# The last two expert places of a mixture-of-experts loop: results kept on the chip, and stored rows gathered one place sooner

### What does this kernel compute?

```python
def routed_moe(tokens, ...):       # written out in short
    # each token goes to its two chosen experts e, with weights row_w
    hid = jax.nn.silu(xblk @ w_gate[e]) * (xblk @ w_up[e])
    y = hid @ w_down[e]
    out = jnp.zeros((n_tok + 1, d_), F32).at[row_tok].add(y * row_w[:, None])
```

### What was edited?

Places 13 and 14 swap sizes: place 13 has 96 rows, place 14 has 64. Place 14 is no longer stored: its result goes to rows 0 to 63 of `y_slots` and place 15's to rows 64 to 127. Four matmuls of 64 rows begin the spreading with place 14's result before the last down projection, and place 15's matmuls complete them; four more matmuls take both at once. The matmuls that kept the clock up are gone. The gathers of stored rows begin when place 13 has been stored, the eighth behind the fetch for the next pass; VectorE adds four of them ahead of place 15's hidden product and four behind its turning.

```diff
-LAST_FIVE = [MIDDLE, NARROW, MIDDLE, NARROW, MIDDLE]
+LAST_FIVE = [MIDDLE, NARROW, MIDDLE, MIDDLE, NARROW]
...
-N_ROWS = sum(KINDS[:15])
+N_ROWS = sum(KINDS[:14])
...
+                    if final:
+                        for n in range(4):
+                            pe.wait_ge(sem(f"moe0_taken{n}"), wide_it + 2)
+                            last = pe.matmul(banks_mem[:, n], silu_g[0:64, 1, n // 2 * P:(n // 2 + 1) * P],
+                                             y_slots[0:64, n % 2], start=True, stop=False)
                     whole = start_job("dn0", it)
...
                         for n in range(8):
                             t, a = n // 2, n % 2
-                            rows = slice(64 * a, 64 * a + 64)
-                            if n == 4:
-                                keep_clock(5, use(0, "dn0")[0])
+                            rows = slice(64 if n < 4 else 0, P)
                             pe.wait_ge(sem(f"moe0_taken{n % 4}"), wide_it + 2 + n // 4)
-                            last = pe.matmul(banks_mem[:, n % 4], silu_g[rows, 1, t * P:(t + 1) * P], y_slots[rows, 0],
-                                             start=True, stop=True)
+                            last = pe.matmul(banks_mem[:, n % 4], silu_g[rows, 1, t * P:(t + 1) * P], y_slots[rows, a],
+                                             start=(n >= 4), stop=True)
                             last.then_inc(sem(f"moe0_filled{n % 4}"), 1)
...
-            for e in range(10, N_EXP):
+            for e in range(10, N_EXP - 1):
                 fetch(p * N_EXP + e + 1, KINDS[(e + 1) % N_EXP])
...
                     if (t, c) == (3, 1):
+                        fetch(p * N_EXP + N_EXP, KINDS[0])
                         pool.wait_ge(sem("pass_chain"), p * PASS_STEPS + 15)
...
-                final = l == 0 and rows_out is None
-                if final:
+                final = l == 0 and rows_out is None and not kept
+                if kept:
                     act.wait_ge(sem("y_stored"), 32 * it + 32)
                     act.sem_inc(sem("y_all_stored"), 1)
...
+                if kept or final:
+                    act.wait_ge(*moe_filled(0, "dn0", it))
+                    whole, rows = banks_mem[:, use(0, "dn0")[0]], slice(0, 64) if kept else slice(64, P)
+                    act.activation(y_slots[rows, 0], whole[0:64], ACT.Copy)
+                    act.activation(y_slots[rows, 1], whole[64:128], ACT.Copy).then_inc(moe_taken(0, "dn0", 0)[0], 1)
+                    act.sem_inc(sem("y_stored"), 32)
+                    return
...
+                    expert(p, 14, BUFFER[4], NARROW, BUFFER[5], kept=True)
                     expert(p, 15, BUFFER[5], NARROW, BUFFER[0])
...
-                if l == 0 and final:
-                    col = dve.value_load(expert_at[0:1, 15:16], min_val=0, max_val=N_EXP)
+                for n in range(2) if l == 0 and final else ():
+                    col = dve.value_load(expert_at[0:1, 14 + n:15 + n], min_val=0, max_val=N_EXP)
                     r_, w_ = (a[:, :, bass.ds(col, 1)] for a in (rank, weight_of))
+                    half = slice(64 * n, 64 * n + 64)
                     for t in range(nt):
-                        dve.tensor_scalar(select[:, 1, t], slot_of[:, 1], r_[:, t], w_[:, t], ALU.is_equal, ALU.mult)
+                        dve.tensor_scalar(select[:, 1, t, half], slot_of[:, 1, half], r_[:, t], w_[:, t], ALU.is_equal, ALU.mult)
...
                 if l == 0:
                     token_ids(g + 1)
+                if l == 0 and final:
+                    dve.wait_ge(sem("acc_cleared"), 1)
+                    add_rows(p, (0, 1))
...
                 if l == 0 and final:
-                    dve.wait_ge(sem("acc_cleared"), 1)
-                    add_rows(p, (0, 1, 2, 3))
+                    add_rows(p, (2, 3))
                     for n in range(8):
...
-                        expert(p, 10 + c, LAST_FIVE[c], 7 * p + 4 + (c + 1) // 2 if c in (1, 3) else None)
-                    expert(p, 15, NARROW, 7 * p + 7, final=True)
+                        expert(p, 10 + c, LAST_FIVE[c], 7 * p + (0, 5, 0, 6, 7)[c] if c in (1, 3, 4) else None)
+                    expert(p, 15, NARROW, final=True)
```

More of the change, by code:

```diff
@@ L2042, in gather, with expert @@
                     take("spread", g, spread[:, par].rearrange("p n m -> p (n m)"), n=2 * P)
-            def expert(p, e, par, kind, then, rows_out=None):
+            def expert(p, e, par, kind, then, rows_out=None, kept=False):
                 it = g = p * N_EXP + e
                 wide_it = with_added(it, p) if l == 0 else it
-                final = l == 0 and rows_out is None
-                if final:
+                final = l == 0 and rows_out is None and not kept
+                if kept:
                     act.wait_ge(sem("y_stored"), 32 * it + 32)
@@ L2089, in expert @@
                     return
+                if kept or final:
[5 more added lines that the diff above has]
+                    return
                 for n in range(1 if narrow else 2 - l):
                     take(f"dn{n}", it, y_slots[:, n])
-                if final:
-                    act.sem_inc(sem("y_stored"), 32)
-                elif l == 0:
+                if l == 0:
                     for n in range(2):
@@ L2110, in experts @@
                             expert(p, i * 5 + c, BUFFER[c], FIVE[c], BUFFER[c + 1], y_dram[bass.ds(row, FIVE[c])])
-                    for c in range(5):
+                    for c in range(4):
                         row = ROWS_AT[10 + c]
                         expert(p, 10 + c, BUFFER[c], LAST_FIVE[c], BUFFER[c + 1], y_dram[row:row + LAST_FIVE[c]])
+                    expert(p, 14, BUFFER[4], NARROW, BUFFER[5], kept=True)
                     expert(p, 15, BUFFER[5], NARROW, BUFFER[0])
@@ L3401, in _tabs @@
     t["slots"] = np.broadcast_to(np.concatenate([f, near, near, near, none, none, near]), (P, 512))
-    t["turn"] = np.broadcast_to(np.concatenate([SORTED_AT, ROWS_AT, KINDS, 1.0 / np.array(KINDS), KINDS[:15] + [0]]), (P, 80))
+    t["turn"] = np.broadcast_to(np.concatenate([SORTED_AT, ROWS_AT, KINDS, 1.0 / np.array(KINDS), KINDS[:14] + [0, 0]]), (P, 80))
     t["iota"] = np.broadcast_to(np.arange(NX), (P, NX))
```

### What did one profiled run look like?

How to read it: one execution, slowest core, us unless ns; L and a number is a source line. 1 busy time by engine, 2 the same in 40 slices (tenths; PEclk the granted TensorE clock), 3 DMA queues, 4 the chain that set the end, 5 groups by cost and what they waited for, 6 DMA issues and landing times.

```text
span 2101.1 us, 26781 instructions
## 1 busy us (share of the span) xinstructions
PE 2004.5 (95%) x10580; PEld 1145.3 (55%) x10580; DVE 758.7 (36%) x1661; ACT 402.9 (19%) x873; POOL 102.2 (5%) x95
## 2 busy tenths in 40 slices
PE   6999998999999999999999999999998999999998
PEld 3777875753333334333565533333333776679887
DVE  4377449333111102113456311111111698531511
ACT  3013222231001000101335211111111223331100
POOL 0000007010000000001000100000000000100000
PEclk9999999999999999999999999999999999999999
DMA  9731359126999999999732699999999723315240
GB/s 367 285 121 41 121 194 397 59 112 236 410 417 414 410 419 410 406 408 386 261 116 90 260 427 428 429 408 429 427 428 420 283 101 112 131 46 195 80 160 21
DMA packets 115317, 570.70 MB, mean 272 GB/s; under 512 B 6304, under 2 KB 21920, under 8 KB 90640
## 3 DMA queue, kind: packets, MB, share of 16 engines
q1 hardware_dynamic: 105232, 537.41, 64.2%
q0 software_dynamic: 6832, 26.18, 3.4%
q10 hardware_dynamic: 3152, 5.67, 0.7%
HBM read 560.72 MB, written 8.52 MB: 271 GB/s over the span
## 4 chain that ended last, share of the span: by engine, by line
PE 72%; DMA 8%; DVE 6%; issue 2%; ACT 1%; DVEq 0%; POOL 0%; ACTq 0%; SPq 0%; POOLq 0%
PE banks L675 14%; PE banks L1204 8%; PE banks L1141 8%; DMA weight_ring<-in_moe_w_down 5%; PE banks L1316 5%; PE banks L1181 3%; PE banks L1655 3%; PE banks L774 3%; PE banks L906 2%; PE banks L1270 2%; DVE pages L2282 2%; PE banks L1158 2%; PE banks L689 2%; PE banks L1610 2%; PE banks L1633 1%
## 5 line engine op out<-in xcount | busy, mean ns | idle before, releaser
L675 PE MATMUL banks<-pages,weight_ring 128*128 128x256 f32 (+1 forms) x1344 | 302.8, 385 | 1.7 <-ACT pages L1911 0.7
L675 PEld LDWEIGHTS banks<-pages,weight_ring 128*128 128x128 f32 x1344 | 253.8, 190 | 52.2 <-issue 16.2
L2282 DVE TENSOR_TENSOR pages<-banks,pages 128x512 f32<-128x512 f32 (+3 forms) x227 | 135.2, 629 | 376.2 <-PE banks L1111 178.1
L1204 PE MATMUL banks<-weight_ring,pages 128*64 128x512 f32 x964 | 216.3, 595 | 6.3 <-DMA weight_ring<-in_moe_w_gate 2.4
L2033 ACT ACTIVATE pages<-banks 128x512 f32<-128x512 f32 (+1 forms) x147 | 82.3, 572 | 671.7 <-PE banks L1141 132.6
L1141 PE MATMUL banks<-weight_ring,pages 128*64 128x512 f32 x896 | 197.4, 594 | 4.4 <-DMA weight_ring<-in_moe_w_up 2.7
L2282 DVE TENSOR_TENSOR pages<-pages 128x512 f32<-128x512 f32 (+11 forms) x259 | 163.7, 650 | 28.1 <-ACT pages L1887 21.2
L2282 DVE TENSOR_TENSOR pages<-pages,banks 128x512 f32<-128x512 f32 (+1 forms) x41 | 28.2, 688 | 402.2 <-PE banks L1204 176.0
L1204 PEld LDWEIGHTS banks<-weight_ring,pages 128*64 128x64 f32 x964 | 67.3, 137 | 148.6 <-issue 132.9
L1141 PEld LDWEIGHTS banks<-weight_ring,pages 128*64 128x64 f32 x896 | 62.6, 137 | 131.4 <-issue 125.9
L1316 PE MATMUL banks<-weight_ring,pages 128*64 128x512 f32 x512 | 114.3, 596 | 9.6 <-DVE pages L2910 9.0
(11 more groups left out here) (379 smaller groups left out, 2372.1 us busy)
## 6 DMA issues: line engine op xcount, KB each, us to landing
weight_ring<-in_moe_w_down SPq DMA_DIRECT2D x64, 2048.0 KB, 18.4
weight_ring<-in_moe_w_gate SPq DMA_DIRECT2D x62, 2048.0 KB, 17.8
weight_ring<-in_moe_w_up SPq DMA_DIRECT2D x62, 2048.0 KB, 19.1
weight_ring<-in_ada_w SPq DMA_DIRECT2D x24, 2048.0 KB, 19.4
weight_ring<-in_even_w_in SPq DMA_DIRECT2D x18, 2048.0 KB, 19.2
weight_ring<-in_odd_w_in SPq DMA_DIRECT2D x8, 2048.0 KB, 9.2
weight_ring<-in_odd_w_out SPq DMA_DIRECT2D x6, 2048.0 KB, 8.3
weight_ring<-in_odd_w_qkv SPq DMA_DIRECT2D x3, 2048.0 KB, 13.2
```

Of the source, the lines that this page charges most:

```text
L675: last = pe.matmul(b[:, 0:w], s[:, k, m * P:(m + 1) * P], src(k)[:, t0:t0 + w], start=(k == 0), stop=(k == nk - 1))
L1204: last = pe.matmul(to, xg[:, par, k, 64 * half:64 * half + 64], rows, start=(half == 0 and k == 0), stop=(half == 1 and k == 3))
L2282: return dve.tensor_tensor(out_, a, b, op)
```

### How fast was the old version?

| what | value |
| --- | --- |
| median of three runs | 2106.52 us (2102.9 to 2107.48) |
| profiled execution: its own time, its span | 2102.99 us, 2101.1 us |
| TensorE, VectorE, ScalarE busy, share of the span | 95%, 36%, 19% |
| DMA over the span | 570.70 MB, mean 272 GB/s |
| DMA from 940 to 977 us, and from 977 to 986.8 us | 401 and 413 GB/s |
| TensorE on place 12 (96 rows), place 13 (64 rows) | 867.29 to 902.84 us, 902.84 to 925.99 us |
| TensorE's waits for weights, places 14 and 15 | 0.74, 1.17, 0.18, 1.37 and 1.18 us |
| first gather of stored rows issued | 977.00 us |

### Did it help?

The kernel now needs 0.73% more time.

The changed kernel is slower: its ratio to the kernel before is 1.0073, with a 95% interval of 1.0057 to 1.0089, about 15 us. Its runs took 2116.02, 2121.09 and 2122.21 us; a fourth, at 2625.66 us with a granted clock of 0.751 instead of 0.99, is left out of the ratio. The profiled execution took 2116.02 us with a span of 2114.2 us, 13.1 us more than before. The granted clock of the whole span is 0.993, as before.

What follows compares the result with a forecast made beforehand. Bounds: DMA engines streaming 12 MB of weights per expert, then VectorE's chain after the last weights. 6.5 us won against 6.8 us net delay gives nothing, plus at most 2 us for ring slots: 2107 us, range 2101 to 2112.

Steps and rivals of the forecast that it cites:

- all eight row additions: VectorE's adding of the eight gathered row sets: with gathers one place sooner, all can precede use of the last weights.
- The delay of the last weights: Last down projection: 3.05 MB of gathers delay its weights about 7.4 us, fewer stores give back 0.6: net 6.8 us.
- strongest way to the other side: Gathers only fill DMA gaps, weights come some 2 us late, 4.5 us won, time 2102; faster by over 0.2%: 0.22.
- Two places of 96 rows in a row: Places 13 and 14: ring slots free later, but two chunks stay in flight; counted at most 2 us.
- The tail behind the landing weights: From the last down weights' landing to the loop's last addition: 10.8 us instead of 17.3, 6.5 us won at equal landing.
- eight additions in 5.3 us: VectorE's final additions at the loop's end: 3.68 + 1.35 us, about 5.3 us with the gap between them.

### Why was the prediction wrong?

It forecast no change (2107 us, 2101 to 2112), and the change made the kernel slower by a ratio of 1.0073 (1.0057 to 1.0089), about 15 us.

**The main cause** is a wait that the prediction never listed. The change issues the fetch of token rows for the next pass behind seven gathers of stored rows, in one queue. While weights stream, that queue moves only 17 to 19% of the bytes, so the fetch took 31.4 us to land, at 994.2 us, and TensorE, which in its program order must turn those rows before it can turn the hidden rows and use the last down weights, stood for 12.72 us. With only this order of the fetch put into the kernel before, where it made GpSimd issue the fetch 18.8 us later, TensorE waited 16.3 us for it and the kernel took 1.0053 of its time (1.0033 to 1.0073). With the turning moved behind the last down projection in the changed kernel, its ratio fell from 1.0073 to 1.0034 (1.0017 to 1.0051), and the last addition of the loop came 11.8 us sooner. With the fetch put back ahead of the gathers it landed after 11.3 us, and yet nothing was won (1.0073 again): VectorE's four early row additions, which stand ahead of the hidden product, then waited for the gathers and ended only at 992.4 us, and TensorE stood for 11.0 us. Both consumers of the slow queue had been placed ahead of the last down projection.

**The step that failed** is that the prediction let "all eight row additions" lie "before the last weights are used" at no cost, and left the fetch for the next pass, which the change moves behind the gathers, out of its sum without a reason. The additions did end while the last weights were still in use (at 1002.7 us, the down projection at 1007.8), but the price was in the order: four of them stand ahead of the hidden product, and their gathers ahead of the fetch. The prediction asked who loses bandwidth to the gathers, the weights, and not who waits for the gathers' queue: TensorE, 12.72 us.

- *The delay of the last weights, put at 6.8 us.* Mis-sized: they landed about 2.7 us later than before. The sum let 3.05 MB of gathers pass ahead of them in full. In the trace GpSimd's queue moved 1.2 MB more than before from 951 to 986.8 us: the gathers got as many packets as the weights (226 to 224 in the last 9.8 us), but packets of 3.5 KB against 15.0 KB. TensorE had no wait for weights in the last down projection, in the changed kernel or with the turning moved. The prediction's own "strongest way to the other side", the weight queue keeping its share and the weights coming some 2 us late, was thus what happened; it didn't bring the 4.5 us, for the gathers and the fetch were late instead.
- *Two places of 96 rows in a row, at most 2 us.* Right as far as the traces show. TensorE had no wait for weights in places 13 and 14 and came to place 15 2.5 us sooner; the last up chunk was issued at 952.25 us instead of 950.68, and the last up projection started at 977.25 us against 976.02 before. Not tried alone.
- *The tail behind the landing weights, 17.3 us down to 10.8.* Wrong in two terms. The four matmuls for place 14 come between the turned hidden rows and the down projection: 3.76 us in the changed kernel, 5.61 with the turning moved. And the spreading was taken to be paced by VectorE, eight additions in 5.3 us. It is paced by TensorE: 10.68 us, with the granted clock at 0.50 from 1012.2 to 1017.3 us, and 7.33 us at the full clock with the turning moved. Before, its first four matmuls alternated between the two halves of the rows and took 1.99 us; the four of place 14 all use one half and take 3.70 us at the full clock. From the end of the last down projection to the last addition it took 13.7 us before, 12.8 in the changed kernel and 9.5 with the turning moved; the forecast leaves 7.1 for that part.
- *The clock.* The prediction has no term for it. The matmuls that kept it up are gone, and no run put them back, so what they are worth is not shown. With TensorE kept busy for 11.4 of the 12.7 idle us the spreading still took 10.67 us, so the idle time is not what slowed it. Before, with those matmuls in place, the clock was at 0.50 from 1001 to 1003.5 us too. What made it fall stays open.

What is left open: with the wait out of the way the kernel was still 1.0034 of the time before, some 7 us. In its trace the loop ends 4.6 us later than before; the trace puts that on the later hidden product (983.77 against 979.72 us), the four matmuls ahead of the down projection, and a clock that was at 0.70 to 0.84 there, less the shorter tail. These parts were read from the trace and not tried one by one. The other 2.6 us lie behind the loop and are not explained: over the six kernels traced, that part of the program took from 1092.8 to 1099.6 us.

### What carries over to other kernels?

When a transfer is moved earlier, list everything that shares its queue and everything that waits for that queue, and not only what shares the bandwidth. Read in the DMA view how many packets and how many MB each queue moves where both are busy: here the queue with packets of 3.5 KB beside one with 15.0 KB got 19% of the bytes, so its transfers landed late while the weights came only 2.7 us later. Nothing that needs such a queue should stand, in an engine's program order, ahead of the work that ends the stage.

### What did the runs show of the hardware?

- Two busy queues shared the DMA engines nearly packet by packet (226 to 224 packets), though the packets of one had 3.5 KB and of the other 15.0 KB. A fetch of 96 rows of 4 KB took 31.4 us behind seven gathers while weights streamed, and 11.3 us when it was issued ahead of them; its instruction on GpSimd took 0.91 us. The Trainium skill's page "Perfetto Trace Analysis" says of such DMA instructions, in its section on SWDGE (GPSIMD), that the profile's end is the end of making descriptors and not of moving the data; the 0.91 us beside the 31.4 us agree with it.
- Four matmuls of 64 rows took 1.99 us when they alternated between the two halves of the rows, and 3.70 us when all used the same half, both at the full clock. The page "TensorE: Matmul & The Clock Gate" of the Trainium skill says, in its part on packing small matmuls, that matmuls on different row groups run at the same time; the two durations agree.
- TensorE's clock fell to half (0.50 granted, the 1.2 GHz level) within the spreading both after 12.7 us of idle time and a busy stretch of 15 us, and with that idle time filled with matmuls. The fall came behind a wait of 1.39 us in both. In the kernel before it stood at 0.50 in the spreading too (1001 to 1003.5 us).
